# The last pass's output stage of a gated two-branch block, regrouped into two rounds of tokens, with the final norm in two parts

**Trace summary.** The page is one execution under the profiler, slowest core; times in us unless marked ns, Lnnn a source line. Parts: engine busy times, 40 slices in busy tenths (PEclk is TensorE's granted clock), DMA queues, the critical chain, the costliest instruction groups (busy, mean ns, idle before and its releaser), DMA issues.

```text
span 2959.6 us, 60334 instructions; the slowest of 8 cores (2835.7 to 2959.6 us)
## 1 busy us (share of the span) xinstructions
PE 2866.4 (97%) x21390; PEld 1957.6 (66%) x21390; DVE 1575.9 (53%) x2600; ACT 1364.7 (46%) x2875; POOL 348.5 (12%) x652
## 2 busy tenths in 40 slices
PE   7999999999999999999999999999999999999996
PEld 2444577566777777776667777777766677777774
DVE  4977877567665221256676662212566766511124
ACT  5576575665764211136657642111366576411111
POOL 2111111011011111110111111111101111111111
PEclk9999999999999999999999999999999999999998
DMA  9988956678787988889787779888886777777883
GB/s 213 203 134 172 189 94 118 112 138 151 123 135 121 160 157 138 145 153 197 133 147 128 136 121 159 160 139 139 160 195 132 151 127 138 118 121 126 167 143 108
DMA packets 124428, 429.23 MB, mean 145 GB/s; under 512 B 13952, under 2 KB 14208, under 8 KB 121056
## 3 DMA queue, kind: packets, MB, share of 16 engines
q0 software_dynamic: 90000, 327.33, 67.9%
q1 hardware_dynamic: 34128, 97.96, 11.3%
HBM read 736.54 MB, written 15.97 MB: 254 GB/s over the span
## 4 chain that ended last, share of the span: by engine, by line
PE 82%; DVE 7%; issue 4%; DMA 3%; ACT 3%; DVEq 0%; SPq 0%; ACTq 0%; POOLq 0%
PE ps L696 71%; PE ps L717 6%; DVE sb_cacc L1268 2%; DMA sb_ybuf<-x_all 2%; DMA sb_ring<-wn 1%; PE ps L833 1%; PE ps L783 1%; DVE sb_vm L1151 1%; DVE sb_hT L1151 0%; DVE sb_xdec L1286 0%; DMA sb_dec<-acd 0%; DVE sb_H L1311 0%; PE ps L821 0%; PE ps L798 0%; DVE sb_scT L1352 0%
## 5 line engine op out<-in xcount | busy, mean ns | idle before, releaser
L696 PE MATMUL ps<-sb_hT,sb_ring 128*128 128x384 bf16 (+2 forms) x11520 | 1686.0, 305 | 16.3 <-DVE sb_gz L1237 6.4
L696 PEld LDWEIGHTS ps<-sb_hT,sb_ring 128*128 128x128 bf16 x11520 | 1117.8, 98 | 503.5 <-issue 30.5
L597 POOL DMA_DIRECT2D sb_ring<-wn x624 | 330.4, 531 | 2551.5 <-PE ps L696 2171.4
L1268 DVE SCALAR_TENSOR_TENSOR sb_cacc<-sb_xpre,sb_cols,sb_cacc 128x640 f32<-128x640 f32 (+1 forms) x576 | 479.3, 833 | 235.0 <-ACT sb_cacc L965 193.7
L696 PE MATMUL ps<-sb_ybuf,sb_ring 128*128 128x256 bf16 (+1 forms) x3072 | 425.1, 299 | 0.0
L1243 DVE TENSOR_TENSOR sb_dec<-sb_dec,ps 128x384 f32<-128x384 f32 x192 | 93.6, 487 | 613.6 <-PE ps L696 613.6
L696 PE MATMUL ps<-sb_vm,sb_ring 128*128 128x256 bf16 (+2 forms) x2688 | 409.7, 312 | 0.7 <-ACT sb_gmx L885 0.4
L983 ACT ACTIVATE sb_dec<-ps,sb_cols 128x384 f32<-128x384 f32 x192 | 100.7, 528 | 618.9 <-PE ps L696 618.8
L696 PEld LDWEIGHTS ps<-sb_ybuf,sb_ring 128*128 128x128 bf16 x3072 | 300.6, 98 | 116.7
L696 PEld LDWEIGHTS ps<-sb_vm,sb_ring 128*128 128x128 bf16 x2688 | 262.7, 98 | 131.3 <-issue 4.6
L717 PE MATMUL ps<-sb_ring,sb_hT 128*128 128x512 bf16 x960 | 218.5, 381 | 7.7 <-DVE sb_vst L1401 6.2
(11 more groups left out here) (197 smaller groups left out, 2158.1 us busy)
## 6 DMA issues: line engine op xcount, KB each, us to landing
sb_ring<-wn POOLq DMA_DIRECT2D x624, 512.0 KB, 6.8
sb_dec<-acd SPq DMA_DIRECT2D x24, 1280.0 KB, 10.9
sb_ybuf<-x_all SPq DMA_DIRECT2D x48, 256.0 KB, 11.2
sb_ybuf<-x_all SPq DMA_DIRECT2D x32, 320.0 KB, 13.3
out<-sb_ybuf SPq DMA_DIRECT2D x32, 320.0 KB, 13.4
sb_xpre<-x_all SPq DMA_DIRECT2D x13, 320.0 KB, 7.6
sb_cacc<-x_all SPq DMA_DIRECT2D x12, 320.0 KB, 5.4
sb_xTg<-x_all SPq DMA_DIRECT2D x10, 320.0 KB, 7.9
```

Of the source, the lines that this page charges most:

```text
L597: e.dma_start(out=ring[:, i % NSLOT, :], in_=wn[block_of(name, n)]).then_inc(*on("w%d" % (i % NSLOT), h.weights[i], by=16))
L696: m = e.matmul(pb(b, 0, hi - lo), lhsT=wv[:, kc, :], rhs=rhs[kc][:, lo:hi], start=(kc == 0), stop=(kc == 15))
L1268: e.scalar_tensor_tensor(out=cacc[:, m % NCA, 0:w], in0=xpre[:, m % NCV, t:t + w], scalar=cols[:, C_CW + 32 * t + ci:C_CW + 32 * t + ci + ...
```

**Old kernel.**

| | before |
|---|---|
| time, median of 3 runs | 2959.41 us |
| profiled execution, its own time | 2961.13 us |
| span of the slowest core (core 3) in it | 2959.6 us |
| spans of odd cores / even cores | 2954.8 to 2959.6 / 2835.7 to 2840.3 us |
| mean granted TensorE clock, odd cores | 0.993 to 0.994 of full speed |
| busy: TensorE / VectorE / ScalarE / GpSimd | 97% / 53% / 46% / 12% |
| chain that ended last | TensorE 82%, VectorE 7%, issue 4%, DMA 3%, ScalarE 3% |
| moved by DMA | 429.23 MB, mean 145 GB/s |

**Reference program.**

```python
h = rms_norm(x, norm_w[l])
proj = h @ w_in[l]                               # (b, s, IN_PROJ_DIM)
...
y_a = gmlp_spatial_gating(u, v, z_a, ln_v_w[l], ln_v_b[l], w_spatial[l], b_spatial[l])
y_b = ssd_branch(z_b, xbc, dt_raw, conv_w[l], conv_b[l], dt_bias[l], a_log[l], d_skip[l], ssm_norm_w[l])
branch_d = jnp.einsum('bsne,ned->bsnd', jnp.stack([y_a, y_b], axis=2), w_branch[l])
merged = jnp.sum(jax.nn.sigmoid(gate_logits + b_gate[l]) * branch_d, axis=2)
x = x + merged @ w_out[l]
return rms_norm(x, final_norm_w)
```

**Change tried.** For the last pass, the output projection takes all 16 blocks over the 384 tokens of the first segment, then all 16 over the 256 of the second. Its weights are used twice, so all 16 blocks stay on chip: seven in the ring, nine in tiles that are no longer read (`Kc` and `H` for blocks 0 to 3, `hT` for 9 to 13). GpSimd loads blocks 0 to 3 ahead of the ring load of gate block g0 14, and 9 to 13 after the load of block 8. The final norm of the last pass is done in two parts: squares, sums, factor, multiplies and stores of the 384 tokens are placed into the second round, those of the 256 behind it. VectorE does all the multiplies, in place in `xnew`. Earlier passes keep their order.

```diff
+    def parts(self, p):
+        return list(range(self.ls(p) + 1)) if p == self.last else [self.ls(p)]
+
+    def part(self, p, s):
+        return self.seg(p, s) if p == self.last else (0, self.n(p))
+
+    def resident(self, w):
+        return w[0] == self.last and w[1] == "o" and (w[2] < 4 or 9 <= w[2] < 14)
...
-            t = 160 + d
-            self.project(pl, f, at(t), p, "o", d)
-            pl.put(at(t + 2.2), "na", "o", p, d)
-        pl.put(at(177.3), "nf", p)
-        pl.put(at(178.8), "rf", p)
-        for d in range(16):
-            pl.put(at(179.5 + 0.3 * d), "fo", p, d)
+            if p < self.last:
+                self.project(pl, f, at(160 + d), p, "o", d)
+                pl.put(at(162.2 + d), "na", "o", p, d, ls)
+            else:
+                t = 160.0
+                for s in range(ls + 1):
+                    share = self.segs(p)[s][1] / nc
+                    pl.put(at(t + share * d), "pj", p, "o", d, s)
+                    pl.put(at(t + share * (d + 1) + 0.05), "ev", p, "o", d, s)
+                    pl.put(at(t + share * (d + 2) + 0.2), "na", "o", p, d, s)
+                    t += 16 * share
+        t = 160.0
+        for s in self.parts(p):
+            t = 176.0 if s == ls else t + 16 * self.segs(p)[s][1] / nc
+            pl.put(at(t + (1.3 if s == ls else 1.0)), "nf", p, s)
+            pl.put(at(t + (2.8 if s == ls else 1.3)), "rf", p, s)
+            for d in range(16):
+                pl.put(at(t + (3.5 + 0.3 * d if s == ls else 1.6 + 0.28 * d)), "fo", p, d, s)
...
+        kept = [ap.bitcast(BF16) for ap in (Kc[:, 0:8, :].rearrange("p a n -> p (a n)"), Kc[:, 8:16, :].rearrange("p a n -> p (a n)"),
+                                            H[:, 0:4, :].rearrange("p a n -> p (a n)"), H[:, 4:8, :].rearrange("p a n -> p (a n)"))]
+        kept += [hT0[:].rearrange("p k n -> p (k n)")[:, 2048 * i:2048 * i + 2048] for i in range(5)]
...
-                    e.wait_ge(*at("fp" if fo_by_pool(h, p, d) else "fo", p, d))
+                    lo, hi = h.part(p, s)
+                    e.wait_ge(*at("fo", p, d, s))
                     o = h.ocol[p] + d * h.n(p)
-                    e.dma_start(out=out_d[:, o:o + h.n(p)], in_=fo_place(h, p, d)).then_inc(
-                        *on("out%d" % (d % 4), p, d, by=16))
+                    e.dma_start(out=out_d[:, o + lo:o + hi], in_=xnew[:, d, lo:hi]).then_inc(
+                        *on("out%d" % (d % 4), p, d, s, by=16))
...
+            def load_kept(d):
+                w = (h.last, "o", d)
+                e.dma_start(out=kept_place(w), in_=wn[block_of("o", d)]).then_inc(*on("wo%d" % d, by=16))
+
             for i in range(NSLOT, len(h.weights)):
+                if h.weights[i] == (h.last, "g0", 14):
+                    e.wait_ge(*at("mk", h.last, 15, h.ls(h.last)))
+                    load_kept(0)
+                    load_kept(1)
+                    e.wait_ge(*at("hb", h.last, 7, h.nc[h.last] - 1))
+                    e.wait_ge(*at("Hn", h.last, 7, h.nc[h.last] - 1))
+                    load_kept(2)
+                    load_kept(3)
                 load(i)
-
-            for d in range(16):
-                if fo_by_pool(h, h.last, d):
-                    if d < 3:
-                        e.wait_ge(*at("rf", h.last))
-                    e.wait_ge(*at("fw", d))
-                    place = fo_place(h, h.last, d)
-                    e.tensor_tensor(out=place, in0=place, in1=frs[:, 0:h.n(h.last)], op=ALU.mult).then_inc(
-                        *on("fp", h.last, d))
+                if h.weights[i] == (h.last, "o", 8):
+                    e.wait_ge(*at("pj", h.last, "g1", 15, h.ls(h.last)))
+                    for d in range(9, 14):
+                        load_kept(d)
...
-                        if fo_by_pool(h, p, i):
-                            e.activation(out=fo_place(h, p, i), in_=xnew[:, i, 0:w], func=AF.Identity,
-                                         scale=cols[:, C_FW + i:C_FW + i + 1]).then_inc(*on("fw", i))
-                        e.activation(out=(fsq[i % 4] if i else nacc["o"])[:, 0:w], in_=xnew[:, i, 0:w],
-                                     func=AF.Square).then_inc(*on("fsq", p, i))
+                        e.activation(out=(fsq[i % 4] if i else nacc["o"])[:, lo:hi], in_=xnew[:, i, lo:hi],
+                                     func=AF.Square).then_inc(*on("fsq", p, i, s))
...
-                elif k == "fo" and not fo_by_pool(h, *u[1:]):
-                    _, p, d = u
-                    w = h.n(p)
+                elif k == "fo":
+                    _, p, d, s = u
+                    lo, hi = h.part(p, s)
                     if d == 0:
-                        e.wait_ge(*at("rf", p))
-                        e.wait_ge(*at("xn", p, 15, h.ls(p)))
-                    e.scalar_tensor_tensor(out=fo_place(h, p, d), in0=xnew[:, d, 0:w], scalar=cols[:, C_FW + d:C_FW + d + 1],
-                                           in1=frs[:, 0:w], op0=ALU.mult, op1=ALU.mult).then_inc(*on("fo", p, d))
+                        e.wait_ge(*at("rf", p, s))
+                        e.wait_ge(*at("xn", p, 15, s))
+                    e.scalar_tensor_tensor(out=xnew[:, d, lo:hi], in0=xnew[:, d, lo:hi], scalar=cols[:, C_FW + d:C_FW + d + 1],
+                                           in1=frs[:, lo:hi], op0=ALU.mult, op1=ALU.mult).then_inc(*on("fo", p, d, s))
```

More of the change, by code:

```diff
@@ L88, in __init__ @@
             if u[0] == "pj" and u[4] == 0:
-                self.weights.append((u[1], u[2], u[3]))
+                if not self.resident((u[1], u[2], u[3])):
+                    self.weights.append((u[1], u[2], u[3]))
             elif u[0] == "vv" and u[3] == 0:
@@ L316, in bank_given_back @@
             return ("Hn", a[0], a[1], sum(self.pairs(a[0])[a[2]]) - 1 if self.main(a[0]) else 0)
-        if k in ("nx", "nf", "da"):
-            return ({"nx": "rq", "nf": "fq", "da": "d5"}[k], a[0])
+        if k in ("nx", "da"):
+            return ({"nx": "rq", "da": "d5"}[k], a[0])
         return ({"ch": "hoc", "vv": "bn", "mx": "mk", "k0": "rsw", "ac": "at0", "cb": "cm",
-                 "yf": "yt", "yd": "yu", "yn": "ye"}[k],) + a
+                 "yf": "yt", "yd": "yu", "yn": "ye", "nf": "fq"}[k],) + a
     def released_by(self, u):
@@ L342, in bank_plan @@
             elif k == "nf":
-                banks = [5, 6][:self.ls(u[1]) + 1]
+                banks = [5 + u[2]] if u[1] == self.last else [5, 6][:self.ls(u[1]) + 1]
             elif k == "nx" and u[2] == (15 if self.early(u[1]) else 0):
@@ L514, in xtile, with kept_place @@
             return (homes[k] if h.early(p) else xnew[:, k, :])[:, 0:h.n(p)]
[L516 to L520, removed]
+        kept = [ap.bitcast(BF16) for ap in (Kc[:, 0:8, :].rearrange("p a n -> p (a n)"), Kc[:, 8:16, :].rearrange("p a n -> p (a n)"),
+                                            H[:, 0:4, :].rearrange("p a n -> p (a n)"), H[:, 4:8, :].rearrange("p a n -> p (a n)"))]
+        kept += [hT0[:].rearrange("p k n -> p (k n)")[:, 2048 * i:2048 * i + 2048] for i in range(5)]
+        def kept_place(w):
+            return kept[w[2] if w[2] < 4 else w[2] - 5]
         def residual_place(h, p, d):
@@ L582, in sync @@
                 elif u[0] == "fo":
-                    _, p, d = u
-                    e.wait_ge(*at("fp" if fo_by_pool(h, p, d) else "fo", p, d))
+                    _, p, d, s = u
+                    lo, hi = h.part(p, s)
+                    e.wait_ge(*at("fo", p, d, s))
                     o = h.ocol[p] + d * h.n(p)
-                    e.dma_start(out=out_d[:, o:o + h.n(p)], in_=fo_place(h, p, d)).then_inc(
-                        *on("out%d" % (d % 4), p, d, by=16))
+                    e.dma_start(out=out_d[:, o + lo:o + hi], in_=xnew[:, d, lo:hi]).then_inc(
+                        *on("out%d" % (d % 4), p, d, s, by=16))
             for d in range(12, 16):
-                e.wait_ge(*at("out%d" % (d % 4), h.last, d))
+                e.wait_ge(*at("out%d" % (d % 4), h.last, d, h.ls(h.last)))
         def gpsimd(e, h):
@@ L646, in weights_here @@
             def weights_here(w):
+                if h.resident(w):
+                    e.wait_ge(*at("wo%d" % w[2]))
+                    return kept_place(w)
                 e.wait_ge(*at("w%d" % (h.w_at[w] % NSLOT), w))
@@ L677, in tensor @@
                         weights_here((p, n, i))
-                    wv = wview(h, (p, n, i)).rearrange("p (k c) -> p k c", k=16)
+                    wv = (kept_place((p, n, i)) if h.resident((p, n, i)) else wview(h, (p, n, i))).rearrange(
+                        "p (k c) -> p k c", k=16)
                     b = bank(u)
@@ L844, in tensor @@
                 elif k == "nf":
-                    _, p = u
+                    _, p, part = u
                     bank(u)
-                    e.wait_ge(*at("nh", "o", p))
-                    e.wait_ge(*at("fsq", p, 15))
-                    for s in range(h.ls(p) + 1):
+                    e.wait_ge(*at("nh", "o", p, part))
```

(55 more changed lines are left out.)

**Estimate beforehand.** TensorE bounds the output stage, so only the uncovered tail can shrink: between VectorE's 9 to 10 us and the store queue's 6 to 7, with smaller last transfers, 9 us off gives 2950.5 us, 8 in 10 within 2946 to 2957.

**Effect.** The edit hardly moved the run time (-0.35%).

| | before | after |
|---|---|---|
| time, median of the 7 undisturbed of 8 runs each | 2960.69 us | 2950.52 us |
| ratio | | 0.9965, 95% interval 0.9956 to 0.9974 |
| last residual add, mean of the four odd cores | 2929.1 us | 2929.0 us |
| tail (from that add's start to the core's end), mean; range | 28.2; 28.1 to 28.2 us | 17.0; 16.6 to 17.2 us |

The change takes 10.2 us off, 0.35%. Their last add comes at the same time on the mean (single cores lie between 2926.7 and 2931.4 us before, between 2927.7 and 2930.4 after), and each core's tail is 11 us shorter.

A forecast was written before the change was run, and what follows sets the result against it.

The forecast's parts named there:

- GpSimd's absence: Tail's final multiplies: 256 wide and without GpSimd, each takes 0.40 us, 16 take 6.4 us against some 15.1.
- TensorE's stage can only lose: Last pass's output stage: TensorE is never idle, 34.00 of 34.00 us, so regrouping cannot shorten this stretch.
- The first part's norm matmuls: Ahead of the tail's norm: these matmuls, now in front, cost 0.65 us.
- VectorE's multiplies, 0.40 us each at 256 wide: Tail: 16 final multiplies without GpSimd take 6.4 us against some 15.1; VectorE ends near 2941, 9 to 10 us sooner.
- The norm ahead of them: Tail, before the final multiplies: narrower and with its table already there, it starts them 1.3 us earlier.
- The stores give some back: SyncE's store queue in the tail: 16 issues at 0.75 us are 12 us, queue ends near 2947, 6 to 7 us sooner.
- smaller transfers: End of the tail: smaller last transfers, given no size of their own, helped set the 9 us estimate.
- VectorE's 9 to 10 us: Tail: VectorE ends near 2941 us, 9 to 10 us sooner than before.
- the queue's 6 to 7: Tail: SyncE's store queue may end near 2947 us, 6 to 7 us sooner.
- No weight comes late: Output stage weights: a block used every 2.6 us in the first round, most fetched ahead, no stall expected.
- the way to the other side: Weight queue: four early kept blocks ahead of ring loads stall TensorE 12.4 us, giving 2963 us; slower overall had 0.07.
- VectorE nearly full in the second round: Output stage's second round: VectorE has about 1.4 us of work per 1.7 us block; a small lag is possible.

**Why the prediction was right.**

The cause of the gain is that the final norm is done in two parts, with the first 384 of 640 tokens multiplied and stored while TensorE still works. The tail behind the last residual add, which no matmul covers, fell from 28.2 to 17.0 us; with two rounds, kept weights and VectorE's multiplies but the norm in one part it was 24.9 us. So 7.9 of the 11.2 us belong to the two parts; the other 3.3 came with taking GpSimd off the multiplies. The forecast had this mechanism. That its 2950.5 us is the measured 2950.52 is in part luck: the gain was 1.2 us larger than forecast, and the kernel before came out at 2960.69 us in the runs beside it, 1.3 above the 2959.41 that the forecast started from.

- **GpSimd's absence.** The forecast put it into one term with the narrower tiles. With VectorE doing all the multiplies in the old order the tail was 3.4 us shorter (24.8). With GpSimd put back into the changed kernel it was 0.45 us longer (17.5). Its absence helps where the multiplies stand in the tail 640 wide, and hardly once 256 are left. Which share it has depends on what is changed first.
- **TensorE's stage can only lose.** Right: it was busy in all of 2700 to 2928 us on core 3. The last add came at 2929.1 us before and 2929.0 after, means of four cores; with two rounds but the norm in one part the time was 2956.99 us, that of the old order with VectorE's multiplies (2956.95). The first part's norm matmuls, put in front, were forecast at 0.65 us and took 0.66 in the chain that ended last.
- **VectorE's multiplies, 0.40 us each at 256 wide, 6.4 us together.** Measured 6.42.
- **The norm ahead of them 1.3 us shorter, being narrower and with its table already there.** Measured 1.7 us (4.6 to 2.9), all of it from the width: the add and square took 0.3 us less, the matmuls 0.6, the factor 0.7. The table load, now in the second round, had cost next to nothing: before, on core 3, it ended at 2933.96 us, beside the norm matmuls, which ended at 2934.05.

```profile
2932.68 1.28 ACT L1125 ACT_TABLE_LOAD   x1
...
2933.67 0.38 PE L855 MATMUL ps<-sb_Hbf,sb_ones 128*128 128x256 bf16 x2
...
2934.20 0.77 ACT L1130 ACTIVATE sb_yrs<-ps 128x384 f32<-128x384 f32 x2
```

- **The stores give some back.** This was the mis-sized term. The forecast took 0.75 us per issue from one row of before, so that the queue would finish 6 to 7 us sooner. Sixteen issues took 9.27 us, 0.58 each, and the queue finished 9.4 us sooner, counted from the last add. The row was one of the dearest: the 16 issues of before took 0.33 to 0.89 us, 0.41 in the median, for stores of 320 KB, and 0.40 in the median after, for 128 KB; so it was not the size that made it dear. Another 1.7 us went behind the last issue: the span ended 6.1 us behind it before and 4.3 after, with the last four stores landing 3.9 to 4.1 us after issue before and 1.8 us (median of 16) after. The forecast put that down to smaller transfers, which is not shown: issued from two queues, the same 128 KB stores landed 3.5 to 3.7 us after issue. The queue still is a limit: it ended 3.4 us behind the last multiply, and issuing from two queues made the tail 1.3 us shorter. The forecast of 9 us split the difference between VectorE's 9 to 10 us and the queue's 6 to 7, and so fell 1.2 us short of the measured 10.2.
- **No weight comes late.** Right. The kept blocks landed 10.9 to 16.3 us after issue (medians), against 5.2 us for a ring load before, and TensorE did not wait: a ring load is issued when the seventh block before it is done, some 26 us ahead of its use at 4.35 us per block, and the last kept blocks were on chip 11 us or more before their first use. So the way to the other side, a 12.4 us stall from four kept blocks queued ahead of ring loads, did not happen.
- **VectorE nearly full in the second round.** Forecast 1.4 us of work per 1.7 us block; busy 15.05 of 17.00 us. No lag came of it: the last add began 0.18 us behind the last matmul, as before. But there is little room left: with the norm in one part and so the squares' sums 640 wide in that round, VectorE did lag, and the last add began 1.03 us behind the last matmul.

The tail's 11.2 us less the 0.66 us of matmuls put in front would make 10.5 us; the medians differ by 10.2.

**What to carry to other kernels.**

When one engine is busy to the end of a stage and a dependent tail follows, split the stage by what the tail depends on (here tokens, not output blocks), so that all but the last part of the tail runs under it; price it as the tail's own rows at the smaller width. Price the queue that stores the results separately from the engine that makes them, from all of its issues and not from one row, since the shorter the arithmetic gets the sooner the issuing and landing of stores set the end. A helper engine that slows the main one in an exposed tail may be worth taking away there, and be worth little once the work is hidden.

**What the runs showed of the hardware.**

- **Two-input multiplies on VectorE and GpSimd take turns.** Beside GpSimd's multiplies a 640-wide one took 2.1 us on VectorE instead of 0.80 (before), and a 384-wide one 1.34 instead of 0.61 (the changed kernel with GpSimd put back). The Trainium skill's page "SBUF — State Buffer", section "SBUF: two separate sides", says that the port pair which these engines share is an exclusive lock, held for a whole instruction; the trace agrees as far as it shows them: while both multiply, each engine finishes one multiply in 2.1 us, one for one, and VectorE is back at 0.80 us once GpSimd's five are done. Core 3, before:

```profile
2939.36 2.11 POOL L635 TENSOR_TENSOR sb_szb<-sb_szb,sb_yrs 128x640 f32<-128x640 f32 x1
2940.00 4.22 DVE L1450 SCALAR_TENSOR_TENSOR sb_xpre<-sb_ybuf,sb_cols,sb_yrs 128x640 f32<-128x640 f32 x2
2941.43 2.11 POOL L635 TENSOR_TENSOR sb_scT<-sb_scT,sb_yrs 128x640 f32<-128x640 f32 x1
```

- **An issue on SyncE's queue has no fixed price.** It took 0.33 to 0.89 us for stores of 320 KB in the tail of before; in the tail after, for 128 KB, 0.33 to 0.62 us and once 1.80 on core 3. What makes the dear ones dear stays open.
- **Narrow rows move more slowly.** In the tail of before, stores of 2,560 bytes per partition moved 5.24 MB in 57.6% of 23.6 us, 385 GB/s while the DMA engines were busy; in the tail after, rows of 1,024 bytes moved 2.10 MB in 44.5% of 14.2 us, 332 GB/s. The tail with two issuing queues, with rows of 1,024 bytes too, gives 329 GB/s. These are the DMA views of core 3 from the first multiply to the end, before and then after:

```profile
q1 hardware_dynamic: 2304, 5.24, 57.6%
```

```profile
q1 hardware_dynamic: 2304, 2.10, 44.5%
```

The Trainium skill's page "DMA: Bandwidth & Descriptors", section "Specifications", gives 512 bytes as the smallest transfer for full rate. Here rows of 1,024 bytes were 14% slower than rows of 2,560, so the measurement decides.
